# Running sums of the stick-breaking heads: unsplit fp32 softplus in place of two fp32r parts

### Which function is being tuned?

```python
def stick_breaking(q, k, v, q_pos, k_pos):
    z = jnp.einsum('bqhd,bkhd->bhqk', q, k).astype(F32) * (q.shape[-1] ** -0.5)
    mask = k_pos[None, :] < q_pos[:, None]
    log_1mb = jnp.where(mask, jax.nn.log_sigmoid(-z), 0.0)
    later = lax.cumsum(log_1mb, axis=3, reverse=True) - log_1mb
    w = jnp.where(mask, jnp.exp(jax.nn.log_sigmoid(z) + later), 0.0)
    return jnp.einsum('bhqk,bkhd->bqhd', w, v.astype(F32))
```

### What was edited?

The running sums of the eight prompt heads read the fp32 softplus itself (`se`) with the fp32 constants, in one pass over the blocks, as the sample's step did already. The split on VectorE, its two buffers and its semaphore go; `stick_log` now raises `sb_sp`, for which the running sum waits.

```diff
                 pe.wait_ge(sb_sp, p_ + 1)
                 if h < SB_H:
+                    S = se[p_ % 4]
                     for j in range(TILES):
                         o = B + OFF[j]
-                        for part in range(2):
-                            S = sps[p_ % 2][:, part, :]
-                            last = nc.tensor.matmul(psf[:, o:o + LEN[j]], cr[:, CR_NEGT, :],
-                                                    S[:, OFF[j]:OFF[j] + LEN[j]], start=False,
-                                                    stop=(part == 1 and j == TILES - 1), skip_group_check=True)
-                            for jj in range(j + 1, TILES):
-                                last = nc.tensor.matmul(psf[:, o + P * (jj - j):o + LEN[j]], cr[:, CR_NEG1, :],
-                                                        S[:, OFF[jj]:OFF[jj] + LEN[jj]], start=False,
-                                                        stop=(part == 1 and jj == TILES - 1), skip_group_check=True)
+                        last = nc.tensor.matmul(psf[:, o:o + LEN[j]], C(C_NEGT), S[:, OFF[j]:OFF[j] + LEN[j]],
+                                                start=False, stop=(j == TILES - 1), skip_group_check=True)
+                        for jj in range(j + 1, TILES):
+                            last = nc.tensor.matmul(psf[:, o + P * (jj - j):o + LEN[j]], C(C_NEG1),
+                                                    S[:, OFF[jj]:OFF[jj] + LEN[jj]], start=False,
+                                                    stop=(jj == TILES - 1), skip_group_check=True)
...
                 for r, cc in stick_parts(h):
                     last = V.scalar_tensor_tensor(S[r, cc], psf[r, B + cc.start:B + cc.stop], 0.0, S[r, cc],
                                                   ALU.max, ALU.add)
-                if h == SB_H:
-                    last.then_inc(sb_sp, 1)
-                else:
-                    link(last)
...
-                if p_ >= 2:
-                    dve.wait_ge(cum_done, p_ - 1)
-                high[0] += 1
-                V.tensor_scalar(sps[p_ % 2][:, 0, :], S[:, :], 1.0, None, ALU.mult).then_inc(sb_high, 1)
-                dve.wait_ge(sb_high, high[0])
-                V.tensor_tensor(sps[p_ % 2][:, 1, :], S[:, :], sps[p_ % 2][:, 0, :].bitcast(F32),
-                                ALU.subtract).then_inc(sb_sp, 1)
+                last.then_inc(sb_sp, 1)
```

More of the change, by code:

```diff
@@ L165, in trunk @@
               place("se2", [ZW], F32, u_at), place("se3", [ZW], F32, u_at + 23552)]
-        sps = [place("sps0", [2, ZW], F32R, a_at + 4 * SC + 17408), place("sps1", [2, ZW], F32R, u_at + 5120)]
         cr = place("cr", [4, P], F32R, tg_at)
@@ L255, in trunk @@
         rqk_ready, half_done, half_free = sem("rqk_ready"), sem("half_done"), sem("half_free")
-        z_done, sb_ln, sb_sp, sb_high, cum_done, sb_w, so_done, so_mix = (
-            sem("z_done"), sem("sb_ln"), sem("sb_sp"), sem("sb_high"), sem("cum_done"), sem("sb_w"),
+        z_done, sb_ln, sb_sp, cum_done, sb_w, so_done, so_mix = (
+            sem("z_done"), sem("sb_ln"), sem("sb_sp"), sem("cum_done"), sem("sb_w"),
             sem("so_done"), sem("so_mix"))
@@ L1712, in _ @@
             stick_log(0)
-            stick_split(0)
             part(8, 0)
@@ L1722, in _ @@
             part(9, 1)
-            stick_split(1)
             ret_add(0)
@@ L1726, in _ @@
             ret_add(1)
-            stick_split(2)
             for p_ in range(2, LAST):
@@ L1735, in _ @@
                 ret_add(2 * p_ - 1)
-                stick_split(p_ + 1)
             stick_mix(2, 4)
```

### What does the profiler show before the change?

The page is one execution under the profiler, slowest core; times in us unless marked ns, Lnnn a source line. Parts: engine busy times, 40 slices in busy tenths (PEclk is TensorE's granted clock), DMA queues, the critical chain, the costliest instruction groups (busy, mean ns, idle before and its releaser), DMA issues.

```text
span 2261.6 us, 40474 instructions
## 1 busy us (share of the span) xinstructions
PE 2199.8 (97%) x17187; PEld 2141.4 (95%) x17187; DVE 1077.8 (48%) x1180; ACT 324.2 (14%) x456; POOL 1175.5 (52%) x646
## 2 busy tenths in 40 slices
PE   8999999999999999999999999999989999999997
PEld 7999999998878999999999999999988789999997
DVE  5441446443747542244754314463966674413433
ACT  2100000101362210000021000002222321100001
POOL 4665656553314566556555655654533256655563
PEclk9999999999999999999999999999999999999998
DMA  4222222221111222222232222222211222222231
GB/s 173 92 96 71 84 100 95 76 96 57 52 39 67 92 74 102 74 93 97 79 112 93 102 74 86 95 89 86 80 38 48 82 85 83 107 72 91 81 114 40
DMA packets 30311, 190.43 MB, mean 84 GB/s; under 512 B 3744, under 2 KB 4128, under 8 KB 11680
## 3 DMA queue, kind: packets, MB, share of 16 engines
q1 hardware_dynamic: 23904, 173.62, 21.4%
q10 hardware_dynamic: 6336, 15.81, 1.9%
HBM read 181.91 MB, written 7.50 MB: 84 GB/s over the span
## 4 chain that ended last, share of the span: by engine, by line
PE 91%; DVE 6%; issue 1%; ACT 1%; DMA 1%; POOL 0%; ACTq 0%; DVEq 0%; POOLq 0%
PE ps L417 75%; PE ps L430 7%; PE ps L677 1%; DVE u L1408 1%; DVE cacc L1786 1%; DVE ssum L1421 1%; DVE rstd L1425 1%; DVE x L1434 1%; PE ps L987 1%; PE ps L1033 0%; PE ps L711 0%; PE ps L588 0%; PE ps L743 0%; PE ps L1013 0%; PE ps L608 0%
## 5 line engine op out<-in xcount | busy, mean ns | idle before, releaser
L417 PE MATMUL ps<-u,wh 128*128 128x272 f32 x6464 | 1080.1, 289 | 11.2 <-issue 5.6
L417 PEld LDWEIGHTS ps<-u,wh 128*128 128x128 f32 x6464 | 917.3, 188 | 13.5 <-issue 6.9
L386 POOL TENSOR_SCALAR wh<-wraw 128x1024 fp32r<-128x1024 f32 (+2 forms) x321 | 348.5, 1086 | 1030.5 <-PE ps L417 746.6
L389 POOL TENSOR_TENSOR wl<-wraw,wh 128x1024 fp32r<-128x1024 f32 (+2 forms) x321 | 826.8, 2576 | 26.7
L417 PE MATMUL ps<-u,wl 128*128 128x272 f32 x3232 | 669.0, 288 | 0.0
L417 PE MATMUL ps<-a,wh 128*128 128x272 f32 x3072 | 511.5, 288 | 1.1 <-issue 1.0
L417 PEld LDWEIGHTS ps<-u,wl 128*128 128x128 f32 x3232 | 504.8, 188 | 0.0
L417 PEld LDWEIGHTS ps<-a,wh 128*128 128x128 f32 x3072 | 435.3, 188 | 2.4 <-issue 1.8
L1450 DVE TENSOR_TENSOR tg<-ps,rstd 128x544 f32<-128x544 f32 x194 | 140.3, 724 | 593.3 <-PE ps L417 585.9
L417 PE MATMUL ps<-a,wl 128*128 128x272 f32 x1536 | 317.5, 288 | 0.0
L417 PEld LDWEIGHTS ps<-a,wl 128*128 128x128 f32 x1536 | 239.5, 188 | 0.0
(11 more groups left out here) (248 smaller groups left out, 1240.1 us busy)
## 6 DMA issues: line engine op xcount, KB each, us to landing
wraw<-in_wf_in SPq DMA_DIRECT2D x87, 1024.0 KB, 4.8
wraw<-in_wf_out SPq DMA_DIRECT2D x32, 1408.0 KB, 5.8
wraw<-in_w_ab SPq DMA_DIRECT2D x12, 1024.0 KB, 4.8
wraw<-in_w_cd SPq DMA_DIRECT2D x10, 1024.0 KB, 4.8
wraw<-in_w_abo SPq DMA_DIRECT2D x8, 512.0 KB, 3.3
wraw<-in_w_cdo SPq DMA_DIRECT2D x8, 512.0 KB, 3.3
out_y<-yout ACTq DMA_DIRECT2D x8, 272.0 KB, 2.1
bt<-in_bias ACTq DMA_DIRECT2D x1, 2048.0 KB, 8.2
```

What stands on the lines that cost most here:

```text
L386: nc.gpsimd.tensor_scalar(wh[:, s, 0:K * P], raw, 1.0, 1.0, ALU.mult, ALU.mult).then_inc(w_high, 1)
L389: nc.gpsimd.tensor_tensor(wl[:, s, 0:K * P], raw, wh[:, s, 0:K * P].bitcast(F32), ALU.subtract).then_inc(w_split[s], 1)
L417: last = nc.tensor.matmul(bank(b0 + 2 * s + half, 0, HT), w[:, s, k * P:(k + 1) * P], act_t[:, k0 + k, part, half * HT:(half + 1) * HT], s ...
```

### How long did it take before?

| what | before |
|---|---|
| median of 3 runs | 2261.25 us |
| profiled execution, its own time | 2263.39 us |
| its span in the trace | 2261.6 us |
| PE busy | 2199.8 us (97%), 17187 instructions |
| DVE busy | 1077.8 us (48%), 1180 instructions |
| ACT busy | 324.2 us (14%) |
| POOL busy | 1175.5 us (52%) |
| mean granted TensorE clock | 0.991 |
| chain that ended last | PE 91%, DVE 6%, issue, ACT and DMA 1% each |

### What did the forecast say?

It took the kernel as bound by TensorE, 97% busy. Terms: 13 - 3 - 0.5 - 2 = 7.5 us, plus 1 us for waits between short fp32 matmuls, giving 2269.75, rounded to 2270 us; range 2263.5 to 2277 us.

### Did it help?

Run time stayed within half a per cent, up by 0.43%.

The changed kernel takes 2271.19 us (median of 4 runs, 2266.49 to 2274.12) against 2261.26 us; the ratio is 1.0043, with a 95% interval of 1.0028 to 1.0058. In a later measurement it took 2271.81 us against 2263.33 us, ratio 1.0036 (1.0022 to 1.0050). The change makes the kernel 0.4% slower.

The account below looks back on a forecast made before the run.

Parts of the forecast that it names:

- The main cause: Running sums on TensorE: 10 fp32 matmuls instead of 20 fp32r ones take 1.6 us more for each of eight heads.
- forecast: 4.3: One head's running sum on TensorE: 4.3 us in fp32, twice the 2.16 us of retention's output, against 2.71 us.
- forecast: 13: Running sums of all eight heads on TensorE: 13 us more if all of it shows.
- VectorE's split was off the path: Stick stretch: no TensorE wait on the split is named, so removing its two VectorE operations saves at most 0.5 us.
- The waits: TensorE's three waits for ScalarE's weights in the stick stretch: the longer sum absorbs 3 of 4.3 us.
- The 0.5 us saved on VectorE's add: TensorE's wait for VectorE's add in the stick stretch: 0.5 us, counted as saved.
- The 1 us for waits between short fp32 matmuls: Running sums on TensorE: 1 us added for waits between the short fp32 matmuls.
- The 2 us given back by a clock that stays up: Slow stretch after the longest wait, 2.1 us: filling the wait may keep the clock up, giving back 2 of some 3 us.
- The strongest way to no slowdown: Stick stretch: waits take 4.3 us, clock returns 3.4, 0.5 saved; 4.8 us or less remains, 2264 us with a slightly cheaper sum.

### Why was the prediction right, and which terms were not?

The prediction was 2270 us with a range of 2263.5 to 2277 us, and slower with a chance of 0.79; the measured 2271.19 us lie in it, 9.9 us above before.

**The main cause was right: the fp32 sum keeps TensorE longer, and TensorE is the engine that the end waits for.** One head's running sum took 2.71 us as 20 fp32r matmuls and takes 4.33 us as 10 fp32 matmuls (forecast: 4.3). A half product right behind a sum became 0.06 us shorter (1.50 against 1.56 us), so eight heads add about 8 x 1.56 = 12.5 us (forecast: 13). With the fp32 sums alone, and VectorE's split kept though nobody read it, the kernel took 2273.09 against 2263.33 us, a ratio of 1.0046 (1.0032 to 1.0060). With the split taken away alone, and the 20 fp32r matmuls kept (both passes read the high part, the low part is left out), it took 2264.14 us, 1.0001 (0.9992 to 1.0011).

The Trainium skill, page "FP8 and Floating Point Precision", section "TensorE Precision Notes", says that true FP32 takes four passes through the array. The trace agrees: an fp32 block of 512 columns took 0.86 us, against 4 x 512 / 2.4 GHz = 0.853 us.

**That VectorE's split was off the path was right, but for 0.28 us.** VectorE lost 20.6 us of work in the stretch of the sums (50.44 to 29.81 us), and where only that was changed the stretch took 97.88 instead of 98.15 us. The prediction had read that TensorE's list of waits names no wait on the split; that is so for the matmuls. But at the last head the weight load waited 0.2 us for the split, and the first matmul of that sum shows 0.51 us in the chain of before:

```profile
696.93 0.51 PE ps L711
```

and 0.23 us with the split taken away alone:

```profile
696.98 0.23 PE ps L711
```

These 0.28 us are what the split cost the path.

**The waits took back 2.5 us, forecast 3.** TensorE's wait for ScalarE's weights fell from 4.3 to 1.8 us, and its idle time in the stretch from 4.86 to 2.31 us: a longer sum fills the time in which the next scores wait. 12.5 - 2.55 = 9.9 us is the price with equal clocks, and the two traces that have the same mean clock of 0.97 in the stretch, before and the fp32 sums alone, differ there by 108.14 - 98.15 = 9.99 us. The slow clock cost both the same: 3.1 us in two falls of the second, and 3.1 us in the one fall of before, where scores, a half product and a sum took 10.37 us (680.99 to 691.36 us) instead of 2.42 + 0.59 + 1.56 + 2.71 = 7.28 us. Its first pieces:

```profile
680.99 2.71 PE ps L677 x8
683.70 1.04 PE ps L681 x4
```

The first trace of the changed kernel, without a fall and without the split, adds up too: 12.5 - 2.55 - 3.1 - 0.28 = 6.6 us, and its stretch is 104.73 - 98.15 = 6.58 us longer.

**The 0.5 us saved on VectorE's add was wrong.** The prediction counted TensorE's one wait for this add as saved once the split is gone. By the code it is the emptying of the one PSUM bank that two half products in a row share, and it stands unchanged at 0.5 us without the split. What was saved is the 0.28 us at the last head.

**The 1 us for waits between short fp32 matmuls was wrong.** There are none: the 20 instructions of a sum follow one another, and their weight loads (busy 3.16 of the 4.33 us) run beside them.

**The 2 us given back by a clock that stays up were wrong as a mechanism.** In before a slow stretch of 10.4 us comes behind the longest wait, of 2.1 us; the prediction tied the one to the other, and held that a filled wait may keep the clock up. The first trace of the changed kernel has no fall in the stretch of the sums, as that would have it, and takes 104.73 us. A second trace of the same kernel has two falls (0.72 from 625.41 to 637.50 us, 0.60 from 677.21 to 685.75 us), each about 3.2 us, and takes 110.57 us; and the second of them follows 37.21 us without a pause on TensorE. Falls come and go between executions of one kernel, so no fixed sum should stand for them. Nor do the longer sums make them more frequent: the mean granted clock of a whole execution is 0.991 on average over nine runs of the changed kernel, and 0.990 over 21 of before. What starts a fall is not settled here.

The misses partly cancelled, so it is in part luck that the forecast comes within 1.2 us of the measured time: 13 - 3 - 0.5 - 2 + 1 = 8.5 us was forecast, 9.9 us measured. It is also not shown that the medians differ by 9.9 us for the very reason that the price with equal clocks is 9.9 us: the two traces of the changed kernel begin their sums 4.40 and 3.00 us earlier than the one of before, and are 6.58 and 12.42 us longer over them. With the fp32 sums alone, whose trace begins them 0.79 us earlier, that reading is cleaner (9.99 us in the stretch, 9.76 us between the medians). The strongest way to no slowdown, 2264 us, needed all waits filled and no fall; the fastest execution of the changed kernel, 2266.49 us, had no fall in the stretch, kept 1.8 us of the waits, and began its sums 4.40 us earlier than the profiled execution of before.

### What carries over to other kernels?

Where TensorE sets the end, an unsplit fp32 operand is not free in place of two fp32r parts, however much VectorE it frees: take the time of a like fp32 product from the trace, and look in the lists of waits, that of the weight loads too, whether the freed engine is waited for at all. Here a head traded some 2.5 us of VectorE for 1.6 us of TensorE, and in all eight heads together TensorE had waited 0.28 us for the first. Before a difference of a few us between two single traces is explained, look at the granted clock of each stretch and take a second trace of the same kernel.

### What was not expected of the hardware?

**Short blocks cost the same either way.** Two fp32r matmuls of 128 columns stand in the chain of before with 0.22 us, and so does one fp32 block of 128 columns in after (two instructions). The price lies in the longer blocks: 512 columns take 0.86 us in fp32, and the two fp32r passes over them 0.23 and 0.29 us. A sum has ten blocks. The first four (512 to 128 columns) went from 1.22 to 2.16 us, the next three (384 to 128) from 0.81 to 1.30 us, the next two (256 and 128) from 0.46 to 0.65 us, and the last (128) stayed at 0.22 us. That is why the whole sum became 4.33 / 2.71 = 1.6 times as long and not twice. The chain of before at the first four blocks and the last of its first sum:

```profile
605.62 0.23 PE ps L711
605.84 0.35 PE ps L715 x3
606.20 0.29 PE ps L711
606.48 0.35 PE ps L715 x3
...
608.10 0.22 PE ps L711 x2
```

**A copy of 224 ns took 2486 ns.** Two small copies on VectorE ran beside two operations of GpSimd. In the trace of before GpSimd's subtraction (577.00 us, 2.41 us) and the second copy started together, and the copy ended at 579.49 us, just behind it. In both traces of the changed kernel the copy came through in 224 ns, GpSimd's operation took 2.49 us, and the sums began at 601.22 and 602.62 us instead of 605.62 us. In the traces of before, of the fp32 sums alone and of the split taken away alone the copy was held. In all five the two began within 0.01 us of each other, so the trace doesn't show what decides, and it isn't shown whether the changed kernel comes through always or by chance. The Trainium skill, page "SBUF — State Buffer", section "Who interferes with whom", says that the two engines share a pair of ports as an exclusive lock, and that against a VectorE instruction in a two-port mode, which a copy can be in, the second to issue blocks fully. The trace agrees in that the held copy ends when GpSimd's operation ends; which of the two was second can't be read at 0.01 us. Moving the copies was worth 0.9993 (0.9983 to 1.0003) in the median, so its effect on the result stays open.

**The clock fell without a pause on TensorE.** In the second trace of the changed kernel the granted clock was 1.00 (2.4 GHz) over 37.21 us, in all of which TensorE was busy by the records, and then 0.60 over the next 8.54 us: it stayed at 1.00 up to 678.6 us and was 0.50 (1.2 GHz) from 678.8 us, so this stretch holds time at both levels. The Trainium skill, page "TensorE: Matmul & The Clock Gate", section "Part 1: The HAM clock gate", says that the gate is set by how busy the engine has been recently. The busy time in the trace doesn't show why it fell here. Ahead of the scores in which it fell stood 48 matmul instructions of 32 columns (2.35 us); the first trace has the same 48 without a fall, so they alone don't decide it.
